# One decoder layer on 8 cores: the first weight tile of each recurrence step goes between the two halves of the step's input projection

## The edit

In each step but the first, the second half of the input projection is multiplied after the first tile of the step and not before it. The first tile goes between the halves. Everything else keeps its place in the text of the loop, which means that `conf_stat(1)`, written between `xr(c, 1)` and the tile loop, now stands ahead of the second half of step 11.

```diff
                 for c in range(KC):
                     xr(c, 0)
-                    xr(c, 1)
+                    if c == 0:
+                        xr(c, 1)
                     if c == 0:
                         pe.wait_ge(x96_made, 4)
                     if c == 11:
                         conf_stat(1)
                     for i, t in enumerate(SLOTS[c]):
+                        if c and i == 1:
+                            xr(c, 1)
                         if c == 3 and i == 2:
                             pe.wait_ge(const_in, 16)
                             window_transposes(0)
```

## What the kernel has to compute

```python
def mixer(x):                                   # x: 512 x 2048
    xr, gr, ca, cg, g_rnn, g_conf = split(x @ w_in + b_in)
    xr = causal_dwconv(xr, width 4)
    r = sigmoid(blocks(xr) @ w_a + b_a); i = sigmoid(blocks(xr) @ w_x + b_x)   # 16 blocks of 128
    a = exp(-8 * r * softplus(-lam)); u = sqrt(1 - a * a) * (i * xr)
    h[t] = a[t] * h[t-1] + u[t]                 # recurrence over all 512 tokens
    y_rnn = (h * gelu(gr)) @ w_rnn_out
    c = silu(layer_norm(causal_dwconv(ca * sigmoid(cg), width 31)))
    y_conf = c @ w_conf_out + b_conf_out
    return (sigmoid(g_rnn) * y_rnn + sigmoid(g_conf) * y_conf) @ w_mix_out
```

## The kernel as it stood

| | |
|---|---|
| median of 3 executions | 1155.69 us (1154.86 to 1158.74) |
| profiled execution, its own time | 1156.79 us |
| span of its slowest core (core 6) | 1155.0 us; the others 1144.9 to 1153.5 us |
| busy in that span | TensorE 920.2 us (80%), VectorE 518.6 (45%), ScalarE 212.7 (18%), GpSimd 127.6 (11%) |
| transfers | 376.26 MB, mean 326 GB/s |

### Profiler output for the unedited kernel

The page is one execution under the profiler, slowest core; times in us unless marked ns, Lnnn a source line. Parts: engine busy times, 40 slices in busy tenths (PEclk is TensorE's granted clock), DMA queues, the critical chain, the costliest instruction groups (busy, mean ns, idle before and its releaser), DMA issues.

```text
span 1155.0 us, 11503 instructions; the slowest of 8 cores (1144.9 to 1155.0 us)
## 1 busy us (share of the span) xinstructions
PE 920.2 (80%) x4712; PEld 434.5 (38%) x4712; DVE 518.6 (45%) x903; ACT 212.7 (18%) x289; POOL 127.6 (11%) x148
## 2 busy tenths in 40 slices
PE   5899999999899999788679986734666768666664
PEld 3555445555445565223126432712222322111111
DVE  4534777579766644311011001499999870000001
ACT  3433323433235534100011100200000000000000
POOL 1000000000000000000000010132333223233210
PEclk8999999999999999898999999867999558999999
DMA  9988899999999899999999999899999999999996
GB/s 284 333 299 291 291 317 321 343 344 332 343 340 337 286 327 308 337 342 344 334 345 344 334 344 339 258 331 341 341 331 344 340 330 344 344 332 342 338 335 217
DMA packets 54692, 376.26 MB, mean 326 GB/s; under 512 B 6104, under 2 KB 6232, under 8 KB 10480
## 3 DMA queue, kind: packets, MB, share of 16 engines
q1 hardware_dynamic: 34048, 235.80, 60.8%
q0 software_dynamic: 18432, 134.23, 34.1%
q10 hardware_dynamic: 2160, 5.51, 1.5%
HBM read 373.94 MB, written 0.52 MB: 324 GB/s over the span
## 4 chain that ended last, share of the span: by engine, by line
PE 45%; DMA 36%; DVE 9%; issue 7%; ACT 2%; SPq 0%; POOL 0%; DVEq 0%; ACTq 0%; POOLq 0%
DMA ring<-d_peer_v,expert_rows 16%; PE psum L422 12%; DMA ring<-d_peer_u,expert_rows 6%; PE psum L465 5%; PE psum L467 5%; PE psum L466 5%; PE psum L435 4%; DMA ring<-d_k 3%; DMA ring<-d_xo 3%; DMA ring<-d_mix 3%; DMA ring<-d_q 3%; PE psum L651 2%; PE psum L439 2%; DVE work L1419 2%; PE psum L637 1%
## 5 line engine op out<-in xcount | busy, mean ns | idle before, releaser
L772 PE MATMUL psum<-ring,act_spread 128*64 128x512 f32 x512 | 124.5, 612 | 65.4 <-DMA ring<-d_peer_v,expert_rows 65.4
L755 PE MATMUL psum<-x_rows,pick_row 128*128 128x512 f32 x256 | 115.1, 549 | 49.2 <-DVE work L1419 49.1
L1419 DVE SCALAR_TENSOR_TENSOR work<-ring,psum 128x1024 f32<-128x1024 f32 x128 | 147.9, 1217 | 13.8 <-DMA ring<-d_peer_u,expert_rows 12.6
L465 PE MATMUL psum<-x_hi,w_hi 128*128 128x512 f32 x256 | 103.5, 404 | 13.3 <-DVE w_lo L1016 8.7
L1258 DVE SCALAR_TENSOR_TENSOR residual<-residual,psum 128x1024 f32<-128x1024 f32 x3 | 3.7, 1222 | 245.0 <-PE psum L772 195.1
L422 PE MATMUL psum<-ring,work 128*64 128x512 f32 x384 | 91.9, 617 | 26.7 <-DMA ring<-d_xo 9.8
L467 PE MATMUL psum<-x_hi,w_lo 128*128 128x512 f32 x256 | 101.3, 396 | 0.0
L466 PE MATMUL psum<-x_lo,w_hi 128*128 128x512 f32 x256 | 101.3, 396 | 0.0
L422 PE MATMUL psum<-ring,x_window 128*64 128x512 f32 x384 | 88.7, 607 | 8.4 <-DMA ring<-d_gconf 4.1
L772 PEld LDWEIGHTS psum<-ring,act_spread 128*64 128x64 f32 x512 | 32.2, 138 | 158.3 <-DMA ring<-d_peer_v,expert_rows 109.6
L755 PEld LDWEIGHTS psum<-x_rows,pick_row 128*128 128x128 f32 x256 | 48.5, 236 | 114.7 <-DVE work L1419 114.2
(11 more groups left out here) (226 smaller groups left out, 1022.3 us busy)
## 6 DMA issues: line engine op xcount, KB each, us to landing
ring<-d_cg SPq DMA_DIRECT2D x16, 1024.0 KB, 15.1
ring<-d_ca SPq DMA_DIRECT2D x16, 1024.0 KB, 13.8
ring<-d_gr SPq DMA_DIRECT2D x16, 1024.0 KB, 10.4
ring<-d_grnn SPq DMA_DIRECT2D x16, 1024.0 KB, 13.8
ring<-d_gconf SPq DMA_DIRECT2D x16, 1024.0 KB, 15.5
ring<-d_rnn SPq DMA_DIRECT2D x16, 1024.0 KB, 16.2
ring<-d_cfo SPq DMA_DIRECT2D x16, 1024.0 KB, 10.4
ring<-d_mix SPq DMA_DIRECT2D x16, 1024.0 KB, 30.0
```

The lines of the kernel that those rows point to most:

```text
L465: pe.matmul(xr_bank, wh, xh, start=kk == 0, stop=False)
L755: ins = pe.matmul(psum[:, 2 + 2 * (i % 3) + b, :], pick[:, t * QUAD:(t + PARTS) * QUAD], x_rows[:, k * HALF + b * BANK:k * HALF + (b + 1) ...
L772: ins = pe.matmul(psum[k * OWN:(k + 1) * OWN, b, :], spread[:, n * OWN:(n + 1) * OWN], ring[g % SLOTS_ALL][:, k * HALF + b * BANK:k * HALF ...
L1419: dve.scalar_tensor_tensor(junk[k][:, :], ring[t % SLOTS_ALL][:, k * HALF:(k + 1) * HALF], 1.0, pair(1 + i % 3), ALU.mult, ALU.mult, accum ...
```

## Forecast, written ahead of the run

The transfer stream, delayed in the mixer until `xr(15, 1)` ends, was taken as the bound. Steps 1 to 9 (+4.0), steps 10 to 15 (+14.8) and behind the mixer (-2.0) gave +16.8 us: 1172.5 us, range 1163 to 1179.

## Measured

Slower: a run takes 1.8% more time than it did.

The changed kernel takes **1.0175 times** the time of the kernel before (95% interval 1.0143 to 1.0208): medians 1177.9 and 1157.38 us of ten executions each. That is 20 us, where 16.8 were forecast. Set against the 1155.69 us of the prediction, it is 1175.9 us for the 1172.5 forecast, inside the range.

The account below looks back on a forecast made before the run.

Parts of the forecast that it names:

- The bound: Whole kernel: the end moves as the transfer stream is delayed through the mixer, set by the end of `xr(15, 1)`.
- TensorE's own additions: Steps 1 to 15: +0.33 us a step for kind changes, +0.37 for gates in some; 4.9 us in steps 1 to 9.
- Step 11: `conf_stat(1)` waits 6.2 us for VectorE's sum ahead of the second half: +7.2 us from `xp` 10 to `xp` 11.
- The clock: Behind step 11's gap TensorE's clock falls and slows the tile and second half: +1.7 us, bounds 0 and 3.4.
- Steps 1 to 9: Late buffer release by `w_lo` delays loads in steps 4, 5 and 7: step 10 begins 4 us later, bounds -2.5 and +7.
- Behind the mixer: After step 15's projection `mem`, issued later, finds the stream empty and lands sooner: -2.0 us.
- The stream that isn't delayed: Rival, steps 1 to 9: `w_lo` doesn't delay the stream, they give -2.5 to 0 us; 1166 us, chance 0.22.
- the one that hides it all: Rival, steps 10 to 15: tiles loaded ahead cover the late `xr(15, 1)`; 1156 us, chance 0.06.
- the faster one: Rival, inside the projection: early buffer release lets more loads in, the stream gains 9 us; 1152 us, chance 0.04.
- more losses than I took: Rival, mixer: stream empty in most steps or clock low longer; +23 us and more, 1179 us or above, chance 0.13.
- my own case: Whole kernel: the summed forecast holds, 1168 to 1177 us, chance 0.55.
- `xp` of step 11 comes about 13 us later: Sign to look for: step 11's projection eviction starts about 13 us later than 367.11 us.

Follow-up runs that it names:

- e1: The changed kernel with the second statistic moved back behind the second half of step 11; ratio 1.0054 to the kernel before.
- e4: The kernel before with only the second statistic moved between the halves of step 11, no tile moved; ratio 1.0059 to the kernel before.
- e2: The kernel before with the first tile between the halves in steps 1 to 9 only; ratio 1.0024 to the kernel before.
- e5: The changed kernel with the next step's `xr` weights issued behind the third tile, not the second; ratio 1.0154 to the kernel before.
- e10: The changed kernel with the statistic behind step 11's second half and the `xr` weights issued behind the third tile; ratio 1.0051 to the kernel before.
- e6: The kernel before with the next step's `xr` weights issued behind the third tile, as a control; ratio 0.9975 to the kernel before.
- e3: The kernel before with the split in steps 10 to 15 only, the statistic between step 11's halves; ratio 1.0118 to the kernel before.

## Afterwards

### Why it came out as it did, point by point

- **The bound.** As read: the end moves with the last projection. `xp` 15 +21.4, first `mix` tile +20.2, span +19.5.
- **TensorE's own additions.** From `xp` 11 to `xp` 15 the change costs 90.7 - 86.7 = 4.0 us, for 3.8 forecast from rounds, gates and the moved tile. In steps 1 to 9 they are 9 x 0.33 + 1.48 (the wait for `cwin`, 0.96 to 2.44) = 4.5 us, for 4.9.
- **Step 11.** The mechanism and the chain's size held: 6.02 us of gap for 6.2. The whole is 31.1 - 21.8 = 9.3 us, for 7.2 + 1.7. The clock was the term a little too small: 2.15 us measured on core 5 for 1.7, since the lower level held for all of the 4.3 us of work behind the gap. e1 and e4 show cause and size from both sides. The Trainium skill (TensorE: Matmul & The Clock Gate, HAM oscillation — how this bites in real kernels) says that a kernel pays for the slow start at each such gap anew; by that rule the gap of step 11 costs once, and the trace agrees, with 0.50 behind it and 0.95 as the mean of 377 to 406 us. At the shorter wait of step 6, 2.15 us, it agrees on five cores (0.57 and 0.58 on core 5) and not on the other three.
- **Steps 1 to 9: the step that was mis-sized.** I had 4 us, and it was 8.2 - 2.07 = 6.1 (6.3 in e2). The term that failed is "carried load by load ... +1.5 us from step 4, +1 from step 5 and +1.5 from step 7". The landings show 2 to 3 us lost by step 4, nothing more in step 5 and some 2 in step 7. And its reason was too narrow: I took it that TensorE's 4.9 us would vanish in waits for landings if only `w_lo` were in time, and these waits, which were to become smaller, went from 7.0 to 7.3 us. e5 and e10 divide the 6.1 us: 3.3 go with the place of the late load, which gains nothing in the kernel before (e6). The 2.8 that stay fit TensorE's additions, but no run takes these away alone, and how much each makes in each step is not shown. A term that I had only as a bound came true in part: behind the wait for `cwin` in step 6 the clock falls on five of eight cores and takes 1.7 us from TensorE there. What of this reaches step 10 no run separates.
- **Behind the mixer.** `mem` landed in 9.6 us for 11.9; 1.9 us came back in the span, for 2.0.
- **The rivals.** The stream that isn't delayed is out by the landings; the one that hides it all by e3; the faster one by the gap, which is far above the 1 us at which it would have decided. With more losses than I took, the result, 1176, lies at the upper end of my own case (1168 to 1177), between its 1172.5 and the 1179 of that rival.
- **A slip in the signs.** "`xp` of step 11 comes about 13 us later" doesn't follow from the sum, which gives 4 + 2.07 + 7.2 + 1.7 = 15.0; it was 17.5.

### What to carry to other kernels

When a stage is put between two halves of another, look at every wait whose place in the instruction stream it changes, and at those written between them above all: here a two-matmul statistic moved ahead of half a projection cost 9 of 20 us. A stream of transfers that looks like slack, because an engine waits for it, may give nothing back if its buffers are freed by that same engine: here the engine's waits for landings stayed at 7 us although 4.5 us had been added to its work. And before work is moved away from what a long chain of other engines starts with, count what the chain has left as cover; here it had 0.6 us at one place and 0.3 at another.

### What the runs showed of the hardware

- Going between the two kinds of matmul (128x128 for the projection, 128x64 for a tile) costs a third of a microsecond a round: the projection takes 0.21 us more than the pitch of its matmuls (11.10 for 10.9 us) and the tile ahead of it 0.12 us more than other tiles. With the gates' later waits (0.37 us a step) it gave the steps 12 to 15 to 0.2 us.
- After gaps of 6.02 and 4.64 us the granted clock fell to 0.50 (1.2 GHz), in e4 to 0.57 and 0.58 as a mean of two stretches of 2 us that are partly at the upper level, and both times the two small matmuls behind the gap took 0.69 us for 0.33. A wait of 2.15 us was followed by such a fall on five cores (0.58 and 0.57 in two stretches of 2 us on core 5) and by none on the other three.
- The same program took 700 us behind the mixer on one chip and 710 and 713 on two others, while `xp` 1 to `xp` 10 differed by 2 us and the steps 10 to 15 by 0.2.
